# A written-out order of steps, later exponentials of the mLSTM gates, and three banks for retention's projections

## The diff under test

1. The generators of the list are gone. The list is written out as eight tuples (opening, mLSTM, cross-attention and output of layer 0, retention, mLSTM, cross-attention and output of layer 1). An entry may end in letters that name the engines that take it there (P TensorE, A ScalarE, V VectorE), so that the engines can take one step at different places.
2. In the opening (layer 0, retention) the steps stand in another order. Among others: ScalarE's part of `x_inter` (the copy of the state) stands ahead of TensorE's part, with `p_gate` between, for blocks 0 and 3; `norm_b` of block 3 stands ahead of `s5t` (tables of sines for S5), `x_sc` of block 0 ahead of the block 1 projections it stood among.
3. In the mLSTM parts of both layers ScalarE's share of `p_mi`, three exponentials, becomes a step of its own, `p_me`, behind `p_mq` 1.
4. The projections of retention, the norms of layer 0's later blocks, `memkv` and the sample steps `rs` rotate over banks 0, 1 and 7; before, the projections had 0 and 1, the norms and `rs` bank 7 alone.

```diff
-def period(l, u):
...
-    for k, st in enumerate(xs):
-        out += [st] + ps[k * len(ps) // len(xs):(k + 1) * len(ps) // len(xs)]
-    return out
...
-def plan():
...
+ORDER_OPEN = (
+    ('norm_a', 0, 0), ('norm_b', 0, 0), ('p_qk', 0, 0, 0, 0), ('p_qk', 0, 0, 0, 1), ('p_gate', 0, 0, 0, 0), ('prep', 0), ('norm_a', 0, 1),
+    ('p_gate', 0, 0, 0, 1), ('p_rv', 0, 0, 0, 0), ('p_rv', 0, 0, 0, 1), ('p_rv', 0, 0, 0, 2), ('p_rv', 0, 0, 0, 3), ('norm_b', 0, 1), ('x_sc', 0, 0, 0, 0),
+    ('p_qk', 0, 0, 1, 0), ('s5d', 0), ('x_sc', 0, 0, 0, 1), ('p_qk', 0, 0, 1, 1), ('norm_a', 0, 2), ('norm_b', 0, 2), ('p_rv', 0, 0, 1, 0),
+    ('x_tr', 0, 0, 0), ('x_av', 0, 0, 0), ('p_rv', 0, 0, 1, 1), ('x_st', 0, 0, 0, 0), ('p_rv', 0, 0, 1, 2), ('s5_in', 0, 0), ('p_rv', 0, 0, 1, 3),
+    ('x_inter', 0, 0, 0, 'A'), ('x_st', 0, 0, 0, 1), ('p_gate', 0, 0, 1, 0), ('s5c', 0, 0), ('p_gate', 0, 0, 1, 1), ('x_inter', 0, 0, 0, 'P'),
+    ('x_sqr', 0, 0, 0), ('s5_in', 0, 1, 'P'), ('x_sc', 0, 0, 1, 0), ('p_qk', 0, 0, 2, 0), ('x_sc', 0, 0, 1, 1), ('norm_a', 0, 3), ('p_qk', 0, 0, 2, 1),
+    ('s5_in', 0, 1, 'A'), ('x_tr', 0, 0, 1), ('norm_b', 0, 3), ('x_av', 0, 0, 1), ('p_rv', 0, 0, 2, 0), ('s5t', 0), ('p_rv', 0, 0, 2, 1), ('norm_s', 0, 'V'),
+    ('x_st', 0, 0, 1, 0), ('norm_s', 0, 'PA'), ('x_var', 0, 0, 0), ('p_rv', 0, 0, 2, 2), ('p_rv', 0, 0, 2, 3), ('s5c', 0, 1), ('x_st', 0, 0, 1, 1),
+    ('s5c', 0, 2), ('s5_in_s', 0), ('s5c', 0, 3), ('x_fin', 0, 0, 0), ('s5_in', 0, 2), ('p_gate', 0, 0, 2, 0), ('consts', 0), ('x_inter', 0, 0, 1),
...
+    ('p_rv', 0, 0, 3, 1), ('memkv', 0), ('rs', 0, 2, 'A'), ('x_var', 0, 0, 1), ('x_st', 0, 0, 2, 1), ('p_rv', 0, 0, 3, 2), ('rs', 0, 2, 'P'),
...
+ORDER_MLSTM0 = (
+    ('s5k', 0), ('p_mf', 0, 1, 1), ('x_sc', 0, 1, 0, 0), ('p_mq', 0, 1, 1, 0), ('s5_samp', 0), ('x_sc', 0, 1, 0, 1), ('p_mi', 0, 1, 1), ('x_tr', 0, 1, 0),
+    ('p_mq', 0, 1, 1, 1), ('s5v', 0, 0), ('p_me', 0, 1, 1), ('x_av', 0, 1, 0), ('p_mk', 0, 1, 1, 0), ('x_st', 0, 1, 0, 0), ('s5x', 0, 0),
...
+def plan(engine):
+
+    for order in (ORDER_OPEN, ORDER_MLSTM0, ORDER_ATT0, ORDER_OUT0, ORDER_RET1, ORDER_MLSTM1, ORDER_ATT1, ORDER_OUT1):
+        for name, *arg in order:
+            on = arg.pop() if isinstance(arg[-1], str) else "PAV"
+            if engine in on:
+                yield name, *arg
...
         def norm_b(l, b):
             if l == 0 and b > 1:
-                R.rotate([DB])
+                R.rotate([0, 1, 7])
...
         def p_qk(l, g, b, qk):
-            R.rotate(PB if (l, b) != (0, 0) else range(6))
+            R.rotate([0, 1, 7] if (l, b) != (0, 0) else range(6))
...
         def p_gate(l, g, b, i):
-            R.rotate(PB if (l, g, b) != (0, 0, 0) else range(6))
+            R.rotate(PB if g == 1 else [0, 1, 7] if b > 0 or l == 1 else range(6))
...
         def rs(l, i):
-            R.rotate([DB])
+            R.rotate([0, 1, 7])
...
-        def p_mi(l, g, b):
+        def p_me(l, g, b):
             table(AF.Exp)
             e.wait_ge(*S.mlg.at(l, b))
             e.activation(out=F[3], in_=F[3], func=AF.Exp).then_inc(*S.mle.up(l, b))
```

More of the change, by code:

```diff
@@ L227, in load @@
         return self.sems[self.where[(name, l)][0]], 16
[L230 to L245, removed]
@@ L248 @@
-KVBUF = (0, 1, 2, 3, 4, 5, 6, 7, 8, 0, 1, 6, 7, 8, 0, 1)
-def attention():
-    samples = [[("xk", 0), ("xk", 1), ("ms", 5), ("xk", 2), ("xk", 3)],
[3 rows of a table removed]
[L257 to L268, removed]
@@ L302, in projections @@
[L302 to L326, removed]
@@ new lines @@
+KVBUF = (0, 1, 2, 3, 4, 5, 6, 7, 8, 0, 1, 6, 7, 8, 0, 1)
+ORDER_OPEN = (
[8 more added lines that the diff above has]
+    ('s5c', 0, 2), ('s5_in_s', 0), ('s5c', 0, 3), ('x_fin', 0, 0, 0), ('s5_in', 0, 2), ('p_gate', 0, 0, 2, 0), ('consts', 0), ('x_inter', 0, 0, 1),
+    ('p_gate', 0, 0, 2, 1), ('x_sqr', 0, 0, 1), ('s5_in', 0, 3), ('x_sc', 0, 0, 2, 0), ('p_qk', 0, 0, 3, 0), ('x_sc', 0, 0, 2, 1), ('rs', 0, 0),
+    ('p_qk', 0, 0, 3, 1), ('x_tr', 0, 0, 2), ('x_av', 0, 0, 2), ('rs', 0, 1), ('rs', 0, 2, 'V'), ('p_rv', 0, 0, 3, 0), ('x_st', 0, 0, 2, 0),
+    ('p_rv', 0, 0, 3, 1), ('memkv', 0), ('rs', 0, 2, 'A'), ('x_var', 0, 0, 1), ('x_st', 0, 0, 2, 1), ('p_rv', 0, 0, 3, 2), ('rs', 0, 2, 'P'),
+    ('p_rv', 0, 0, 3, 3), ('x_fin', 0, 0, 1), ('p_gate', 0, 0, 3, 0), ('rs', 0, 3, 'PV'), ('x_inter', 0, 0, 2), ('p_gate', 0, 0, 3, 1), ('rs', 0, 3, 'A'),
+    ('s5c', 0, 4), ('x_sqr', 0, 0, 2), ('p_mf', 0, 1, 0), ('rs', 0, 4), ('x_sc', 0, 0, 3, 0), ('p_mq', 0, 1, 0, 0), ('rs', 0, 5), ('x_sc', 0, 0, 3, 1),
+    ('p_mi', 0, 1, 0), ('rs', 0, 6), ('x_tr', 0, 0, 3), ('p_mq', 0, 1, 0, 1), ('p_me', 0, 1, 0), ('x_av', 0, 0, 3), ('rs', 0, 7), ('p_mk', 0, 1, 0, 0),
+    ('x_st', 0, 0, 3, 0), ('p_mk', 0, 1, 0, 1), ('s5c', 0, 5), ('x_var', 0, 0, 2), ('p_mv', 0, 1, 0, 0), ('p_mv', 0, 1, 0, 1), ('s5c', 0, 6),
+    ('x_st', 0, 0, 3, 1), ('p_mo', 0, 1, 0, 0), ('s5c', 0, 7), ('p_mo', 0, 1, 0, 1), ('x_fin', 0, 0, 2), ('s5c', 0, 8), ('x_inter', 0, 0, 3, 'A'),
+    ('p_gate', 0, 1, 0, 0), ('x_inter', 0, 0, 3, 'P'), ('p_gate', 0, 1, 0, 1), ('x_sqr', 0, 0, 3),
+)
@@ new lines @@
+ORDER_MLSTM0 = (
+    ('s5k', 0), ('p_mf', 0, 1, 1), ('x_sc', 0, 1, 0, 0), ('p_mq', 0, 1, 1, 0), ('s5_samp', 0), ('x_sc', 0, 1, 0, 1), ('p_mi', 0, 1, 1), ('x_tr', 0, 1, 0),
+    ('p_mq', 0, 1, 1, 1), ('s5v', 0, 0), ('p_me', 0, 1, 1), ('x_av', 0, 1, 0), ('p_mk', 0, 1, 1, 0), ('x_st', 0, 1, 0, 0), ('s5x', 0, 0),
+    ('p_mk', 0, 1, 1, 1), ('x_var', 0, 0, 3), ('p_mv', 0, 1, 1, 0), ('s5v', 0, 1), ('p_mv', 0, 1, 1, 1), ('x_st', 0, 1, 0, 1), ('p_mo', 0, 1, 1, 0),
+    ('x_fin', 0, 0, 3), ('s5x', 0, 1), ('p_mo', 0, 1, 1, 1), ('x_inter', 0, 1, 0), ('p_gate', 0, 1, 1, 0), ('p_gate', 0, 1, 1, 1), ('x_xo', 0, 1, 0),
+    ('s5v', 0, 2), ('p_mf', 0, 1, 2), ('x_sc', 0, 1, 1, 0), ('p_mq', 0, 1, 2, 0), ('s5y', 0, 0), ('x_sc', 0, 1, 1, 1), ('p_mi', 0, 1, 2),
+    ('x_mean', 0, 1, 0), ('s5x', 0, 2), ('p_mq', 0, 1, 2, 1), ('x_tr', 0, 1, 1), ('p_me', 0, 1, 2), ('x_av', 0, 1, 1), ('s5v', 0, 3), ('p_mk', 0, 1, 2, 0),
+    ('p_mk', 0, 1, 2, 1), ('x_st', 0, 1, 1, 0), ('p_mv', 0, 1, 2, 0), ('s5x', 0, 3), ('x_var', 0, 1, 0), ('p_mv', 0, 1, 2, 1), ('x_st', 0, 1, 1, 1),
+    ('p_mo', 0, 1, 2, 0), ('s5v', 0, 4), ('x_fin', 0, 1, 0), ('p_mo', 0, 1, 2, 1), ('x_inter', 0, 1, 1), ('p_gate', 0, 1, 2, 0), ('p_gate', 0, 1, 2, 1),
+    ('x_xo', 0, 1, 1), ('s5y', 0, 1), ('p_mf', 0, 1, 3), ('s5x', 0, 4), ('x_sc', 0, 1, 2, 0), ('p_mq', 0, 1, 3, 0), ('x_sc', 0, 1, 2, 1), ('p_mi', 0, 1, 3),
+    ('s5v', 0, 5), ('x_mean', 0, 1, 1), ('p_mq', 0, 1, 3, 1), ('x_tr', 0, 1, 2), ('p_me', 0, 1, 3), ('s5x', 0, 5), ('x_av', 0, 1, 2), ('p_mk', 0, 1, 3, 0),
+    ('p_mk', 0, 1, 3, 1), ('s5v', 0, 6), ('x_st', 0, 1, 2, 0), ('p_mv', 0, 1, 3, 0), ('x_var', 0, 1, 1), ('p_mv', 0, 1, 3, 1), ('s5y', 0, 2),
+    ('x_st', 0, 1, 2, 1), ('p_mo', 0, 1, 3, 0), ('x_fin', 0, 1, 1), ('p_mo', 0, 1, 3, 1), ('s5x', 0, 6), ('x_inter', 0, 1, 2), ('p_gate', 0, 1, 3, 0),
+    ('p_gate', 0, 1, 3, 1), ('x_xo', 0, 1, 2), ('ms', 0, 0), ('x_sc', 0, 1, 3, 0), ('s5v', 0, 7), ('s5_gate', 0, 0, 0), ('x_sc', 0, 1, 3, 1),
+    ('x_mean', 0, 1, 2), ('x_tr', 0, 1, 3), ('s5x', 0, 7), ('s5_gate', 0, 0, 1), ('x_av', 0, 1, 3), ('x_st', 0, 1, 3, 0), ('ms', 0, 1), ('x_var', 0, 1, 2),
+    ('x_st', 0, 1, 3, 1), ('ms', 0, 2), ('s5y', 0, 3), ('s5_gate', 0, 1, 0), ('x_fin', 0, 1, 2), ('x_inter', 0, 1, 3), ('s5_gate', 0, 1, 1),
+    ('x_xo', 0, 1, 3), ('s5_gate', 0, 2, 0), ('x_mean', 0, 1, 3), ('s5_gate', 0, 2, 1), ('s5_sample', 0), ('s5_gate', 0, 3, 0), ('ms', 0, 3),
+    ('xa_g', 0, 0, 0), ('s5_gate', 0, 3, 1), ('xa_g', 0, 0, 1), ('xs', 0, 0), ('x_var', 0, 1, 3), ('xa_q', 0, 0, 0), ('xa_q', 0, 0, 1), ('x_fin', 0, 1, 3),
+    ('ms', 0, 4),
+)
@@ new lines @@
+ORDER_ATT0 = (
+    ('xa_sc', 0, 0, 0), ('xa_q', 0, 1, 0), ('xa_sc', 0, 0, 1), ('xa_av', 0, 0, 0), ('xk', 0, 0), ('xa_g', 0, 1, 0), ('xa_g', 0, 1, 1), ('s5_out', 0, 0, 0),
+    ('xk', 0, 1), ('ms', 0, 5), ('s5_out', 0, 0, 1), ('xk', 0, 2), ('xa_q', 0, 1, 1), ('xk', 0, 3), ('xa_sc', 0, 1, 0), ('xa_av', 0, 0, 1),
+    ('xa_q', 0, 2, 0), ('xa_sc', 0, 1, 1), ('ms', 0, 6), ('xa_av', 0, 1, 0), ('xk', 0, 4), ('ms', 0, 9), ('xa_g', 0, 2, 0), ('xa_g', 0, 2, 1),
[5 rows of a table added]
+)
+ORDER_OUT0 = (
+    ('out', 0, 0, 0), ('out', 0, 0, 1), ('norm_a', 1, 0), ('out_s', 0), ('out', 0, 1, 0), ('norm_b', 1, 0), ('norm_s', 1), ('out', 0, 1, 1),
+    ('norm_a', 1, 1), ('out', 0, 2, 0), ('norm_b', 1, 1), ('out', 0, 2, 1), ('norm_a', 1, 2), ('prep', 1), ('out', 0, 3, 0), ('norm_b', 1, 2),
+    ('out', 0, 3, 1), ('norm_a', 1, 3), ('s5_in', 1, 0), ('s5_in', 1, 1), ('norm_b', 1, 3), ('s5_in', 1, 2),
+)
@@ new lines @@
+ORDER_RET1 = (
+    ('s5_in_s', 1), ('p_rv', 1, 0, 0, 0), ('p_rv', 1, 0, 0, 1), ('p_rv', 1, 0, 0, 2), ('p_rv', 1, 0, 0, 3), ('p_gate', 1, 0, 0, 0), ('p_gate', 1, 0, 0, 1),
+    ('s5_in', 1, 3), ('p_qk', 1, 0, 0, 0), ('p_qk', 1, 0, 0, 1), ('x_sc', 1, 0, 0, 0), ('s5d', 1), ('p_qk', 1, 0, 1, 0), ('x_sc', 1, 0, 0, 1),
```

(44 more changed lines are left out.)

13 lines of the change are left out of this document (6 added, 7 removed), and 13 rows, old and new, of tables (ORDER_ATT0, ORDER_ATT1, samples).

## What the kernel has to compute

```python
hn = _rms_norm(x, norm_w)
proj = jnp.einsum('btd,de->bte', hn, w_in)
(r_q, r_k, r_v, r_g, m_q, m_k, m_v, m_o, m_g, m_i, m_f,
 s_u, s_g, a_q, a_g) = jnp.split(proj, SPLIT_IDX, axis=-1)
rq, rk = _rope(heads(r_q), pos), _rope(heads(r_k), pos) * (RET_DH ** -0.5)
ro, ret_new = _retention(rq, rk, heads(r_v), ret_s)      # chunkwise, state s
ig = m_i + ml_b_i
lf = jax.nn.log_sigmoid(m_f + ml_b_f)
mh, c_new, n_new, m_new = _mlstm(...)                    # exp input gate, max stabiliser
...
mix = jnp.concatenate([ret_out, ml_out, s5_out, xa_out], axis=-1)
y = x + jnp.einsum('bte,ed->btd', mix, w_out)
```

## The kernel as it stood

| | |
|---|---|
| median, range of three runs | 1046.21 us, 1042.27 to 1046.24 |
| profiled execution, its time | 1043.78 us |
| its span (slowest core) | 1042.1 us |
| spans of all cores | 1035.2 to 1042.1 us |
| granted clock of TensorE by core | 0.904 to 0.913 |
| TensorE, matrix products busy | 815.6 us (78%) |
| VectorE busy | 670.6 us (64%) |
| ScalarE busy | 466.4 us (45%), of it table loads 106.5 us in 83 |
| chain that ended last | TensorE 56%, VectorE 17%, issue 11%, ScalarE 9%, DMA 6% |

### One profiled run, no edit

The page is one execution under the profiler, slowest core; times in us unless marked ns, Lnnn a source line. Parts: engine busy times, 40 slices in busy tenths (PEclk is TensorE's granted clock), DMA queues, the critical chain, the costliest instruction groups (busy, mean ns, idle before and its releaser), DMA issues.

```text
span 1042.1 us, 19667 instructions; the slowest of 8 cores (1035.2 to 1042.1 us)
## 1 busy us (share of the span) xinstructions
PE 815.6 (78%) x6972; PEld 403.2 (39%) x6972; DVE 670.6 (64%) x1378; ACT 466.4 (45%) x742; POOL 116.2 (11%) x165
## 2 busy tenths in 40 slices
...
DMA packets 86895, 112.11 MB, mean 108 GB/s; under 512 B 10192, under 2 KB 57488, under 8 KB 85776
## 3 DMA queue, kind: packets, MB, share of 16 engines
...
## 4 chain that ended last, share of the span: by engine, by line
PE 56%; DVE 17%; issue 11%; ACT 9%; DMA 6%; DVEq 1%; POOL 0%; ACTq 0%; SPq 0%; POOLq 0%
PE ps L765 27%; PE ps L1149 10%; DMA s_wch<-w_in 5%; DVE s_wch L1684 4%; PE ps L771 3%; DVE s_F L1684 3%; ACT L1334 1%; DVE s_hnT L1692 1%; PE ps L795 1%; PE ps L897 1%; PE ps L954 1%; PE ps L992 1%; DVE s_mix L1692 1%; DVE s_F L1692 1%; ACT s_F L1339 1%
## 5 line engine op out<-in xcount | busy, mean ns | idle before, releaser
L765 PE MATMUL ps<-s_hnT,s_wch 128*128 128x512 bf16 x1536 | 406.5, 421 | 53.1 <-DMA s_wch<-w_in 16.5
L765 PEld LDWEIGHTS ps<-s_hnT,s_wch 128*128 128x128 bf16 x1536 | 153.5, 106 | 265.8 <-issue 135.7
L1334 ACT ACT_TABLE_LOAD x83 | 106.5, 1283 | 2.5 <-PEq L379 1.1
L1149 PE MATMUL ps<-s_mix,s_wch 128*128 128x512 bf16 x336 | 85.3, 386 | 3.6 <-DVE s_mixs L1684 3.6
L771 PE MATMUL ps<-s_wch,s_hnT 128*128 128x260 bf16 (+1 forms) x512 | 67.7, 284 | 10.2 <-DVE s_F L1684 7.6
L1684 DVE TENSOR_TENSOR s_F<-ps,s_F 128x512 f32<-128x512 f32 x72 | 46.2, 684 | 41.6 <-PE ps L765 14.8
L771 PEld LDWEIGHTS ps<-s_wch,s_hnT 128*128 128x128 bf16 x512 | 49.2, 101 | 23.0 <-issue 12.9
L1684 DVE TENSOR_TENSOR s_ET<-ps,s_kf 128x512 bf16<-128x512 f32 x64 | 41.1, 683 | 23.9 <-PE ps L897 22.9
L1339 ACT ACTIVATE s_gt<-ps 128x512 bf16<-128x512 f32 x32 | 18.9, 597 | 70.2 <-PE ps L765 64.8
L1149 PEld LDWEIGHTS ps<-s_mix,s_wch 128*128 128x128 bf16 x336 | 32.8, 99 | 43.3 <-issue 5.9
L2341 POOL DMA_DIRECT2D s_wch<-w_in x14 | 12.5, 896 | 313.7 <-PE ps L784 91.8
...
## 6 DMA issues: line engine op xcount, KB each, us to landing
...
```

Source lines behind the costliest of these rows:

```text
L765: ins = e.matmul(ps[:, :], lhsT=wb[:, kt, c0:c0 + 128], rhs=hnT[:, kt, ts(b)], start=(kt == 0), stop=(kt == 7))
L1149: ins = e.matmul(ps[:, :], lhsT=wo[:, kt, cc(dt_ % 4)], rhs=mixt(kt, b), start=(kt == 0), stop=(kt == 7))
L1334: e.preload_act_table_set(home)
```

## Expected

TensorE was taken to wait for engines evicting or preparing its operands, not to be at its limit. Opening 9, mLSTM 6 and second-layer retention 1 sum to 16 us, from 1046 to 1030 us, range 1014 to 1044.

## Timing with the edit

Run time went down by 2.7%.

Against the kernel before, the changed one takes a ratio of 0.9733 of its time (95% interval 0.9685 to 0.9781): faster by 28 us of 1046.22. Its median over all four executions is 1028.85 us; two of the four were disturbed (one die at a lower clock than the other, 1039.57 and 1079.93 us) and are left out of the ratio, the other two took 1018.12 and 1017.36 us.

What follows compares the result with a forecast made beforehand.

Steps and rivals of the forecast that it cites:

- The opening: First layer's opening, 42 to 190 us: TensorE's waits of 7.3, 6.5 and 4.1 us, 17.9 together; half removed, 9 us.
- the 20 us load: Opening's weight load at 167.01, 20.03 us: start stays about put; gains ahead of it kept, gains inside it lost.
- The third bank: Second layer's retention: gaining a third bank alone saves 1 us.
- The exponentials: mLSTM, 8 blocks: exponentials behind q's eviction free the bank, 11 us; counted as 6, as VectorE's k products wait too.
- The way to the other side: mLSTM exponentials 1 to 2 us later per block delay k products, bank 7 blocks, opening gives nothing: 1056 us; slower 0.07.

## Looking back

### Why the prediction was right, and where its terms were wrong

The main cause: the written-out opening, with the third bank, lets TensorE finish the memory projection 18.1 us sooner (147.9 us in place of 166.0, median core), and the weight load that waits for it starts that much sooner. With the new opening and the three banks alone the kernel took a ratio of 0.9773 of the time before, with the whole change 0.9733: about 24 of the 28 us. In the profiled executions the median core spans were 1014.0 us, 1012.8 and, before, 1037.2. The new lists without the banks took 12.3 us off the opening, the banks without the new lists 6.9.

- *Direction and total.* Forecast was 1030 us in 1014 to 1044; measured were 1028.85 as the median and a ratio of 0.9733 (0.9685 to 0.9781), 1018 us. The total was inside the range, but with errors of both signs in its terms: 16 us were forecast, 28 came, more in the opening and in layer 1's retention, less in the mLSTM. That the median of 1028.85 lies so near to 1030 is chance: it is the middle between executions of 1018.12 and 1039.57 us.
- *The opening was forecast at 9 us, half of three waits of TensorE* (for the copy of the retention state, the squares of the sample rows and a bank under the rotary products). It gave 18.1 us up to the weight load behind the memory projection and 2.8 in the stretch behind it, up to the next weight load. The three waits fell from 17.9 to 7.7 us, so half was a fair share of them. Missing was the second part of a wait's price. In the kernel before 16 products of 512 columns took 5.91 us closely behind a wait of 4.63 us, and 3.63 in the changed kernel without it. Over the opening the waits fell by 12.3 us and the busy time of the products by 5.6, with the granted clock up from 0.89 to 0.92 (means of the cores). 5.91 us over 16 are 369 ns each, 3.63 are 227. The slow group, from 87.31 us on, had a granted clock of 0.50 up to 91.31 us and of 1.00 from 92.31 on, so it began at the lower level, 1.2 GHz, and ended at the upper, 2.4 GHz; the fast one had 1.00 throughout. The Trainium skill, "TensorE: Matmul & The Clock Gate", part 1, section "Wait — 56ns, not 53.3ns?", puts 512 columns at 426.7 and 215.7 ns from start to start at these levels. The trace agrees: 369 ns lies between the two, 227 near the second.
- *That the 20 us load stays was right* (20.03 before, 20.01 after), and so was that what is gained ahead of it is kept and what is gained inside it is lost: TensorE's product that waits for it comes 20.3 us behind its start in both traces (187.29 and 171.25 us), and TensorE's waits for loads there grew from 7.6 to 9.1 us. That its start stays about where it was holds for the list (16 products more stand before it), but in time it moved from 167.01 to 151.00 us. The stretch from its issue to the next load shrank from 23.5 to 20.7 us. The landing does not end that stretch: in the changed kernel the next load was issued at 170.83 us, the long one landed at 171.01, and GpSimd's list has a memset ahead of it that waited for VectorE up to 169.30.
- *The third bank was forecast at 1 us in layer 1's retention.* With the banks alone this stage went from 142.8 to 139.2 us, 3.6 less, besides 6.9 in the opening; with the whole change it went to 136.7, 6.1 less. So the bank was mis-sized, and it does not act alone: the new list of this stage has several steps moved too, and without the third bank it took 144.2 us, 1.4 more than before. The step that failed was to count the bank in the opening only as part of the order, and here at next to nothing. The waits were in the trace before: in the last 65 us of layer 1's retention TensorE's products waited 4.0 us for ScalarE's evictions into `s_vr` and 4.6 us for VectorE's products into `s_F` (means of the cores). With the banks alone they were 0 and 3.5 us, with the whole change 0 and 0.8.
- *The exponentials were forecast at 6 us of 11,* because VectorE's k products wait for them too. Moved alone in the kernel before, they gave 11.4 us (4.5 and 6.9 in the two mLSTM stretches), the whole of the sum that the prediction had halved. Nor did the k products wait for them: in layer 1 of the changed kernel VectorE began its first k product of a block 0.3 to 2.2 us after the last exponential, and came to it without idle time from other products of its own. In the changed kernel both mLSTM stretches together gave 1.9 us. With the exponentials put back there the stretches were shorter by 2.4 and 3.2 us, and with the mLSTM lists of before put back, by 4.1 and 3.1. The prediction read the change as three exponentials moved within an unchanged list, and that was the failed step: the same lists also move k projections behind S5 steps, and VectorE takes the S5 step first. TensorE then waits for the bank of k, 9.9 us in layer 1's stretch (mean of the cores) beside 0.6 before, 5.0 with the exponentials put back and 4.1 with the old lists. The size of what is taken back rests on one trace of each kernel, and such a stretch changed by 2 us when only retention's banks were changed, which leaves it alone.
- *The way to the other side that it named,* k products held up by later exponentials, showed up in part: TensorE did wait longer for k's bank, at the size of the gain and not beyond it, but VectorE was held up by its own other work and not by the exponentials. Moved alone, the exponentials raised the wait for k from 0.6 to only 3.5 us in layer 1.
- *The clock again.* In layer 1's mLSTM stretch the changed kernel's waits were no longer than those of the kernel with the exponentials back (31.6 and 31.8 us, means), but the products ran 132.6 us and 129.4, at clocks of 0.90 and 0.92. The window rows of the slowest cores of the kernels with the exponentials back and, below, with the old mLSTM lists show it for the full count of products, beside 132.23 us at 0.91 in the changed kernel (length, busy PE, PEld, DVE, ACT, POOL, clock, DMA share, GB/s):

```profile
648.94:809.60 160.66, 129.90 (x1512) 68.95 (x1512) 124.95 (x272) 81.49 (x124) 35.99 (x49) 0.93 0.08 13
```

```profile
643.74:804.94 161.20, 129.68 (x1508) 69.20 (x1508) 126.62 (x272) 81.75 (x124) 36.36 (x49) 0.92 0.07 13
```

So the give-back in layer 1 is for the most part slower products at a lower granted clock, not longer waits in sum. That the places of the waits cause it is argued from rows such as 2.66 and 3.57 us in place of 1.91 for 16 products of 256 columns behind waits of 1.51 and 2.48 us. A wait of 1.59 us left the same products at 1.91 us with the old lists, and no run changed the clock alone. Open as well is which of the shuffled pairs costs most, whether it is the pairs at all or the later place that the exponentials got with them (putting the old lists back undid both), and which of the opening's many moves gives most: only whole lists were tried.
